# Row statistics on DVE, transposed x for blocks 2 to 4, and a normalization by chunks on POOL

## What was changed

The last three blocks of x_all are also passed in as x_t, already transposed, as 12 pairs of chunks of 128 x 1024. The row tiles of these blocks are still loaded, for the statistics alone, into two buffers (XR). DVE takes mean and variance of a tile; POOL computes the inverse deviation and copies both columns into 128 x 128 broadcasts (STAT_COLS). TensorE turns these into PSUM, eight transposes a block (turn_stats), and ACT copies the two banks into ROW_STATS. POOL then subtracts the mean and multiplies by the inverse deviation on each pair of chunks in SBUF (chunk_normed), in three buffers (XC). ACT and DVE make the high and low parts from there. The loads of row tiles 2 and later and of all chunks are issued by ACT. The four key jobs of block 2 become one walk over the contraction with all four banks open (project_keys). In `kernel`, the host lays out x_t from x_all.

```diff
...
@@ -151,6 +152,10 @@
         X = [w32(26240 + 1024 * i, 1024) for i in range(4)]
+        XR, XC = [X[3], w32(48944, 1024)], [x.rearrange("p (k t) -> p k t", k=2) for x in X[0:3]]
+        ROW_STATS = KT[:, 2:4, SEQ - BLK:SEQ]
+        stat_l = w32(48668, 16 * NL).rearrange("p (r n) -> p r n", r=NL)
+        STAT_COLS = [w32(at, 2 * P).rearrange("p (s n) -> p s n", s=2) for at in (47888, 48144, 48400, 1736)]
         W0, W1 = 30336, 38528
@@ -231,6 +236,8 @@
+        late_in, chunk_in = [x_in[3], wada_in[7]], wada_in[2:5]
+
         cond_in = wu_in
...
@@ -368,25 +377,26 @@
         V0 = JOBS.index(("v", 0, 0))
-        late = list(tiles_in(2))
+        late = list(tiles_in(2)) + list(tiles_in(3))
         ORDER += [("b", 0, 0)] + [("e", n, 0) for n in range(4)] + [("n", i, 0) for i in tiles_in(0)]
         ORDER += [("wsq", 0, 0), ("p", 4, 0), ("wsq", 0, 1), ("p", 5, 0), ("e", 4, 0), ("n", late[0], 0)]
         ORDER += [("t", 0, k) for k in range(4)] + [("p", 6, 0), ("e", 5, 0), ("wsc", 0, 0), ("whi", 0, 0), ("wlo", 0, 0)]
         ORDER += [("ohi", 0, 0), ("olo", 0, 0)]
-        ORDER += [("t", 0, k) for k in range(4, KD)] + [("p", 7, 0), ("e", 6, 0), ("hs", 0, 0), ("e", 7, 0)]
+        ORDER += [("t", 0, k) for k in range(4, KD)] + [("p", 7, 0), ("e", 6, 0), ("hs", 0, 0), ("e", 7, 0), ("lr", 2, 0), ("n", late[1], 0)]
         ORDER += [("p", n, 0) for n in range(JOBS_TO[1], V0)] + [("ohi", 1, 0), ("olo", 1, 0), ("whi", 0, 1), ("wlo", 0, 1)]
-        ORDER += [("p", V0, 0), ("wsq", 1, 0), ("wsq", 1, 1), ("n", late[1], 0), ("n", late[2], 0), ("e", V0, 0), ("p", Q0, 0)]
-        ORDER += [("wsc", 1, 0), ("whi", 1, 0), ("wlo", 1, 0), ("whi", 1, 1), ("wlo", 1, 1), ("n", late[3], 0)]
-        ORDER += [("p", n, 0) for n in range(Q0 + 1, U0)]
-        for i in range(4):
-            turns = [("t", 2, 2 * i), ("t", 2, 2 * i + 1)]
-            ORDER += [("p", U0 + i, 0)] + turns if i < 3 else turns + [("p", U0 + i, 0)]
+        ORDER += [("p", V0, 0), ("wsq", 1, 0), ("wsq", 1, 1), ("e", V0, 0), ("lr", 3, 0), ("lc", 0, 0), ("lc", 1, 0), ("lc", 2, 0), ("n", late[2], 0)]
+        ORDER += [("p", Q0, 0), ("n", late[3], 0), ("wsc", 1, 0), ("whi", 1, 0), ("wlo", 1, 0), ("lr", 4, 0), ("p", Q0 + 1, 0)]
+        ORDER += [("p", Q0 + 2, 0), ("rs", 2, 0), ("whi", 1, 1), ("wlo", 1, 1), ("lr", 5, 0), ("p", Q0 + 3, 0)]
+        ORDER += [("n", late[4], 0), ("n", late[5], 0), ("t", 2, 0), ("t", 2, 1), ("p", U0, 0), ("lc", 3, 0), ("lr", 6, 0)]
+        ORDER += [("t", 2, 2), ("t", 2, 3), ("lc", 4, 0), ("lr", 7, 0), ("p", U0 + 1, 0), ("n", late[6], 0), ("t", 2, 4), ("t", 2, 5)]
+        ORDER += [("p", U0 + 2, 0), ("lc", 5, 0), ("t", 2, 6), ("t", 2, 7), ("n", late[7], 0), ("p", U0 + 3, 0), ("lc", 6, 0)]
         PIECES = {2: [0, 0] + [1] * 6, 3: [1, 2, 1, 1, 2, 1, 1, 1], 4: [0] * 8}
+        CHUNK_AT = {(2, 5): 7, (2, 6): 8, (2, 7): 9, (3, 0): 10, (3, 5): 11}
         piece = 8
         for b in range(2, NB + 1):
             if b == 2:
-                ORDER += [("n", tiles_in(b + 1)[0], 0), ("pool", 0, 0)]
+                ORDER += [("pool", 0, 0), ("lr", 8, 0), ("lr", 9, 0)]
             for i in range(8):
@@ -394,8 +404,16 @@
                     piece += 1
-                if b < NB and i < 4 and (b, i) != (2, 0):
-                    ORDER.append(("n", tiles_in(b + 1)[i], 0))
+                if b == 2 and i < 4:
+                    ORDER.append(("n", tiles_in(NB)[i], 0))
+                    if i == 0:
+                        ORDER.append(("lr", 10, 0))
+                if (b, i) in ((2, 1), (3, 0)):
+                    ORDER.append(("rs", b + 1, 0))
+                if (b, i) == (2, 2):
+                    ORDER.append(("lr", 11, 0))
+                if (b, i) in CHUNK_AT:
+                    ORDER.append(("lc", CHUNK_AT[b, i], 0))
                 if b < NB and 4 <= i < 7:
...
@@ -551,10 +569,10 @@
                 sp.dma_start(W_Q[:, h].rearrange("p k n -> p (k n)"), w_in[:, at:at + 256 * KD]).then_inc(wq_in[h], 16)
-            load_x(tiles_in(2)[0])
+            sp.wait_ge(a_tr, KD)
+            sp.dma_start(XR[0], x_all[BLK:BLK + P, :]).then_inc(late_in[0], 16)
             sp.dma_start(W_U.rearrange("p k n -> p (k n)"), w_in[:, 0:KD * PW]).then_inc(wu_in, 16)
-            for i in tiles_in(2)[1:]:
-                load_x(i)
+            sp.dma_start(XR[1], x_all[BLK + P:BLK + 2 * P, :]).then_inc(late_in[1], 16)
@@ -566,11 +584,8 @@
                 more = sum(PIECES[b])
-                tiles = list(tiles_in(b + 1)) if b < NB else []
                 for i in range(more):
                     load_ada(piece + i)
-                    for _ in range(min(len(tiles), 4 if b == 2 else 1) if i else 0):
-                        load_x(tiles.pop(0))
                 piece += more
@@ -663,10 +678,33 @@
-            for i in range(NROW):
+            def chunk_normed(t):
+
+                pool.wait_ge(stats_set, 18 + 2 * (t // 4))
+                pool.wait_ge(chunk_in[t % 3], 16 * (t // 3 + 2))
+                x, (mean, scale) = XC[t % 3], [ROW_STATS[:, s:s + 1, :].to_broadcast([P, 2, BLK]) for s in range(2)]
+                own.step(pool.tensor_tensor(x, x, mean, ALU.subtract))
+                pool.tensor_tensor(x, x, scale, ALU.mult).then_inc(chunk_xhat, 1)
+
+            for i in range(NROW - NL):
                 pool.wait_ge(a_aggr, i + 1)
                 rstd(stat[:, i % 4], rows_of(i)).then_inc(a_rstd, 1)
-
+            for b in range(2, NB + 1):
+                for j, i in enumerate(tiles_in(b)):
+                    st = stat_l[:, i - NROW + NL]
+                    pool.wait_ge(a_aggr, i + 1)
+                    own.step(rstd(st, P))
+                    if b > 2:
+                        pool.wait_ge(stats_mm, 16 + b - 2)
+                    elif j == 0:
+
+                        pool.wait_ge(bias_set, 2)
+                    elif j == 3:
+
+                        pool.wait_ge(v_wlo, 4)
+                    pool.tensor_copy(STAT_COLS[j], st[:, 12:16:3].unsqueeze(2).to_broadcast([P, 2, P])).then_inc(a_rstd, 1)
+                for t in range(4 * (b - 2), 4 * (b - 1)):
+                    chunk_normed(t)
@@ -745,8 +783,13 @@
                 n = KD * place(blk) + k
-                src = ps[:, turn_bank(blk, k), :]
-                act.wait_ge(a_tr, n + 1)
+                if blk >= 2:
+                    t = 4 * (blk - 2) + k // 2
+                    src = XC[t % 3][:, k % 2, :]
+                    act.wait_ge(chunk_xhat, t + 1)
+                else:
+                    src = ps[:, turn_bank(blk, k), :]
+                    act.wait_ge(a_tr, n + 1)
                 if blk:
@@ -763,6 +806,27 @@
                                scale=mod_t[:, KD + k, 1:2], bias=mod_t[:, k, 1:2]).then_inc(a_full, 1)
+
+            def load_late(r):
+                act.wait_ge(a_aggr, NROW - NL + r - 1)
+                act.dma_start(XR[r % 2], x_all[BLK + P * r:BLK + P * (r + 1), :]).then_inc(late_in[r % 2], 16)
+
+            def load_chunk(t):
+                if t < 3:
+                    act.wait_ge(a_tr, 2 * KD)
+                else:
+                    act.wait_ge(a_lo, KD + 2 * (t - 2))
+                act.dma_start(XC[t % 3].rearrange("p k t -> p (k t)"), x_t[t]).then_inc(chunk_in[t % 3], 16)
+
+            def row_stats_copy(b):
+
+                act.wait_ge(stats_mm, 15 + b)
+                if b == 2:
+                    act.wait_ge(v_wlo, 4)
+                else:
+                    act.wait_ge(chunk_xhat, 4 * (b - 2))
+                for s in range(2):
+                    act.activation(ROW_STATS[:, s], ps[:, s, :], ACT.Identity).then_inc(stats_set, 1)
...
@@ -1104,6 +1174,10 @@
+            def late_stats(r):
+                v.wait_ge(late_in[r % 2], 16 * (r // 2 + 2))
+                stats(XR[r % 2], stat_l[:, r], P, a_aggr)
+
             def norm_x(i):
@@ -1264,7 +1338,8 @@
                 h = H[(blk + 1) % 2]
-                v.scalar_tensor_tensor(h[:, k, 1, :], ps[:, turn_bank(blk, k), :], mod_s[:, k, 0:1], h[:, k, 0, :], ALU.mult,
+                src = XC[(4 * (blk - 2) + k // 2) % 3][:, k % 2, :] if blk >= 2 else ps[:, turn_bank(blk, k), :]
+                v.scalar_tensor_tensor(h[:, k, 1, :], src, mod_s[:, k, 0:1], h[:, k, 0, :], ALU.mult,
                                        ALU.subtract).then_inc(a_lo, 1)
...
@@ -1785,9 +1862,8 @@
-                    b2, k2 = next(b for b in range(NB + 1) if place(b) == (n - 2) // KD), (n - 2) % KD
-                    if b2:
-                        pe.wait_ge(a_lo, KD * (b2 - 1) + k2 + 1)
+                    if k < 2:
+                        pe.wait_ge(a_lo, n - 1)
                     else:
@@ -1817,9 +1893,6 @@
                             own_norm(1)
-                        if p == U0 + 3 and k == 3:
-                            turn_x(2, 6)
-                            turn_x(2, 7)
                     mm.then_inc(proj_mm, 1)
@@ -1859,11 +1932,33 @@
                             turn_x(0, 4 * (p - 6) + chunk)
```

(69 more changed lines are left out.)

## The program it belongs to

```python
def layer_norm(x):
    xf = x.astype(jnp.float32)
    mu = jnp.mean(xf, axis=-1, keepdims=True)
    xc = xf - mu
    var = jnp.mean(xc * xc, axis=-1, keepdims=True)
    return xc * lax.rsqrt(var + LN_EPS)
...
h = (layer_norm(x) * (1.0 + sc1) + sh1).astype(dt)
proj = h @ w_in_l                       # [u | q | k | v], each 512 wide
```

## Where the time went without the edit

| what | us |
|---|---|
| time, median of 3 runs (range) | 617.85 (616.38 to 685.65) |
| time of the profiled execution | 613.75 |
| span of its slowest core, the one profiled | 612.0 |
| TensorE matmul busy, of the span | 557.9 |
| DVE, ACT, POOL busy, of the span | 386.4, 314.2, 123.9 |
| TensorE busy from 114 to 133 us (u jobs, turns of block 2) | 17.11 of 19 |
| TensorE busy from 133 to 190 us (block 2 and first key job of block 3) | 57.0 of 57 |
| TensorE busy from 190 to 221 us, 221 to 244 us (block 3) | 30.85 of 31, 22.50 of 23 |
| DMA share and rate from 133 to 190 us | 0.61, 202 GB/s |

### One profiled run, no edit

The page is one execution under the profiler, slowest core; times in us unless marked ns, Lnnn a source line. Parts: engine busy times, 40 slices in busy tenths (PEclk is TensorE's granted clock), DMA queues, the critical chain, the costliest instruction groups (busy, mean ns, idle before and its releaser), DMA issues.

```text
span 612.0 us, 11623 instructions; the slowest of 8 cores (604.5 to 612.0 us)
## 1 busy us (share of the span) xinstructions
PE 557.9 (91%) x4849; PEld 366.6 (60%) x4849; DVE 386.4 (63%) x705; ACT 314.2 (51%) x415; POOL 123.9 (20%) x178
## 2 busy tenths in 40 slices
PE   0789989799999999999889999988999998999993
PEld 0344446564454444444456656468788876988893
DVE  4375565623674434226599888886767689566666
ACT  0184575541231223140488673548789897287841
POOL 2000100000000100300287653211222232610002
PEclk9999999999999999999999999999999998999997
DMA  7997702347565858420720510448755550525201
GB/s 233 327 341 252 232 3 102 100 138 246 180 205 208 274 207 248 139 102 37 241 104 3 207 70 1 137 152 289 271 192 192 197 185 24 196 92 189 96 3 70
DMA packets 21116, 99.22 MB, mean 162 GB/s; under 512 B 3072, under 2 KB 4160, under 8 KB 13512
## 3 DMA queue, kind: packets, MB, share of 16 engines
q1 hardware_dynamic: 21064, 98.48, 47.6%
HBM read 88.27 MB, written 10.21 MB: 161 GB/s over the span
## 4 chain that ended last, share of the span: by engine, by line
PE 51%; DVE 15%; ACT 14%; DMA 10%; issue 6%; POOL 2%; SPq 1%; DVEq 0%; POOLq 0%; ACTq 0%
PE ps L1848 12%; PE ps L1846 10%; PE ps L2302 7%; DMA work<-w_ada 5%; DMA work<-w_gu 4%; ACT work L959 4%; DVE work L1462 4%; PE ps L2266 3%; PE ps L2178 3%; PE ps L1767 3%; PE ps L1795 2%; PE ps L2080 2%; PE ps L2093 2%; PE ps L2067 2%; PE ps L1817 2%
## 5 line engine op out<-in xcount | busy, mean ns | idle before, releaser
L2266 PE MATMUL ps<-work 128*128 128x260 f16 (+2 forms) x1296 | 122.2, 255 | 2.5 <-DVE work L1482 2.5
L2266 PEld LDWEIGHTS ps<-work 128*128 128x128 f16 x1296 | 106.0, 98 | 15.9 <-DVE work L1482 3.4
L1848 PE MATMUL ps<-work 128*128 128x512 f16 x384 | 87.6, 384 | 0.2 <-ACT work L803 0.2
L1846 PE MATMUL ps<-work 128*128 128x512 f16 x384 | 86.1, 379 | 1.7 <-DVE work L1267 1.6
L1462 DVE SCALAR_TENSOR_TENSOR work<-work,scl 128x2048 f16<-128x2048 f32 x22 | 56.2, 2555 | 19.1 <-ACT work L959 19.1
L1848 PEld LDWEIGHTS ps<-work 128*128 128x128 f16 x384 | 37.5, 99 | 43.6 <-issue 1.8
L1846 PEld LDWEIGHTS ps<-work 128*128 128x128 f16 x384 | 36.4, 98 | 45.0 <-DVE work L1284 2.4
L2302 PE MATMUL ps<-work 128*128 128x132 f16 (+2 forms) x792 | 62.1, 238 | 1.0 <-DVE work L1648 0.5
L2302 PEld LDWEIGHTS ps<-work 128*128 128x128 f16 x792 | 55.7, 97 | 5.9 <-DVE work L1648 1.0
L663 POOL TENSOR_TENSOR stat<-stat,small 128x1 f32<-128x1 f32 (+2 forms) x25 | 4.7, 189 | 226.2 <-DVE stat L1105 226.2
L949 ACT ACTIVATE work<-work 128x2048 f16<-128x2048 f32 x22 | 41.8, 1902 | 13.6 <-DMA work<-w_gu 13.6
(11 more groups left out here) (266 smaller groups left out, 834.0 us busy)
## 6 DMA issues: line engine op xcount, KB each, us to landing
work<-w_ada SPq DMA_DIRECT2D x24, 1024.0 KB, 8.2
work<-w_gu SPq DMA_DIRECT2D x22, 1024.0 KB, 5.3
work<-w_down SPq DMA_DIRECT2D x8, 1408.0 KB, 9.4
work<-x_all SPq DMA_DIRECT2D x16, 512.0 KB, 8.3
work<-w_in SPq DMA_DIRECT2D x2, 2048.0 KB, 23.0
kt_out<-work SPq DMA_DIRECT2D x4, 1024.0 KB, 9.7
v_out<-work SPq DMA_DIRECT2D x4, 1024.0 KB, 12.0
work<-w_o SPq DMA_DIRECT2D x1, 4096.0 KB, 16.3
```

The source lines that it names most:

```text
L1846: mm = pe.matmul(ps[:, bank, 0:BLK if b else TS], WKHL[:, wh, i, k, :], h[:, k, xh, :], **se)
L1848: mm = pe.matmul(ps[:, bank, :], h[:, k, xh, cols], WVHL[:, wh, k, :], **se)
L2266: mm = pe.matmul(ps[:, 2 * (u % 3) + w, cols], ghl(j)[:, wh, w, k, :], H2[:, k, xh, cols], start=(k == 0 and (wh, xh) == (0, 0)), stop=(k ...
```

## Timing with the edit

Change in run time: +2.2%.

The changed kernel takes 630.37 us (median of 4 runs, 629.6 to 631.75) beside 617.84 us for the kernel before. The ratio is 1.0218, with a 95% interval of 1.0203 to 1.0234: slower by 2.2%, where a gain of 0.8% was forecast, and outside the range of 607 to 621 us.

What follows compares the result with a forecast made beforehand. TensorE was taken as the bound, busy 57.0 of 57 us where the change acts. The terms 9 - 2.5 - 1.7 - 0.5 gave a gain of 4 to 5 us, so 613 us, range 607 to 621.

Steps and rivals of the forecast that it cites:

- TensorE is the bound and saves about 9 us by the turns: Blocks 2 to 4: 96 turning matmuls removed, about 12 us; three turnings of statistics added, 3.3 us; about 9 us saved.
- 2 to 3 us come back ahead of the u jobs: Before the fourth query job, TensorE waits for statistics of block 2's last row tile, loaded late by ACT; 2 to 3 us.
- The first pooling matmul waits 1.7 us for two copies on ACT: After block 4's statistics, the first pooling matmul waits for two more copies of 512 columns; about 1.7 us.
- A w_ada load costs up to 1 us: Block 3: a 6.67 us load beside a job and piece of about 6.3 us; up to 1 us waited.
- POOL needs 17.5 us of a block's 50, so no wait is expected: Each block: two POOL passes of 2.2 us a chunk, 17.5 us against TensorE's over 50 us; no wait.
- The strongest way to the other side: Block 2's keys wait 10 us or more if POOL's passes double or row loads land late; 625 us; slower by over 2%: 0.05.

## Afterwards

### Why the prediction was wrong

The main cause of the slower time is a line on ACT. ACT was given the loads of the row tiles and of the chunks, each behind a wait for DVE, and the evacuations of the last three u jobs stood behind them. TensorE lost 7.4 us of waits in the keys of block 2, ran steadily only 10.7 us after the keys could have begun, and had its clock at 0.50 from 133 to 143 us. With those evacuations put ahead of the loads, and nothing else changed, the ratio to the kernel before fell from 1.0218 to 1.0033, and the stretch from block 2's first key matmul to block 3's fell from 66.1 to 67.7 us to 56.0 to 57.7 on the eight cores (51.7 to 52.4 before the change). The second cause, smaller, is a backlog on DVE before block 3's keys, of 6.3 us.

The prediction, point by point:

- *TensorE is the bound and saves about 9 us by the turns, and 4 to 5 us are left of them.* Right, as far as it can be seen. The u jobs ended 4.2 us earlier. With both stalls out of the way (evacuations first, and POOL's passes replaced by powers of one column) the kernel ran at 0.9931 of before, a gain of 4.2 us of 613, and in the profiled execution, its fastest, the matmuls that follow block 4's last value job began at 286.4 us in place of 293.3.
- *2 to 3 us come back ahead of the u jobs, as TensorE waits for the statistics of block 2's last tile.* That didn't come: the turns of the statistics began at 108.95 us, with no idle time before them in the timeline. DVE no longer normalizes the tile in place, for which TensorE waited 1.4 us before, and the sum had not counted that in its favour.
- *The first pooling matmul waits 1.7 us for two copies on ACT.* It waited 1.3 us.
- *A w_ada load costs up to 1 us.* 1.0 us on the changed kernel's slowest core, up to 3.2 us on another, and 2.1 to 2.7 us where the first stall was gone; but in block 2, where two pieces now follow the four joined key jobs, and not in block 3.
- *POOL needs 17.5 us of a block's 50, so no wait is expected.* This is the step that failed: the waits ahead of the keys of blocks 2 and 3 were put at nothing, and they were 7.4 and 6.3 us. It compared POOL's own time with TensorE's and looked neither at the order on ACT, which now issues loads ahead of evacuations, nor at DVE beside POOL. The order on ACT made the larger wait: with POOL's passes replaced by powers of one column, and that order kept, TensorE still waited 6.3 us before block 2's keys. POOL's passes took 2.4 and 2.7 us in place of 2.2, which does no harm. But they doubled DVE's low parts (746 to 1416 ns), whose operand the change had moved from PSUM to SBUF; DVE fell behind, and TensorE stood 6.3 us before block 3's keys. With the pooling work moved behind the low parts, and the evacuations first, that stall went and the kernel took 0.9961 of before. The low parts, late by POOL and by a row tile that landed at 132.4 us, also held ACT at its loads, and through ACT the evacuations.
- *The strongest way to the other side: passes twice as long beside DVE, or row loads late, a wait of 10 us before block 2's keys, 625 us.* This is close to what happened in place and size, though the drawn-out side was DVE's: the tile did land late, and TensorE ran steadily 10.7 us late. It was given 5% and its last link, ACT's line, wasn't seen. The diff shows it: three `("lc", ...)` and two `("lr", ...)` between `("p", U0, 0)` and `("p", U0 + 3, 0)`, with their waits in `load_chunk` and `load_late`. The Trainium skill, "PSUM — Partial Sum Buffer", section "Engine vs sequencer instructions", calls ScalarE's queue strictly first in, first out; the trace agrees: an evacuation whose bank was full at 128.5 us began at 138.6.
- *The clock had no term in the sum.* It should have had one for every wait of some us. After 6.2 us without a matmul, 24 matmuls took 8.10 us in place of 5.29, at a granted clock of 0.50.

What isn't settled: in the changed kernel the clock was also lower between 440 and 600 us (0.88 to 0.98 by stretches of 20 us on the slowest core), where the program is the same. One such stretch on core 7, of the changed kernel and of the one with the evacuations first:

```profile
500.00:520.00 20.00, 20.00 (x167) 16.79 (x165) 14.98 (x32) 18.82 (x20) 6.10 (x6) 0.88 0.46 161
```

```profile
500.00:520.00 20.00, 18.01 (x162) 14.98 (x161) 16.35 (x29) 17.82 (x16) 4.07 (x6) 1.00 0.27 99
```

The large feed-forward group took 127.3 us, against 122.2 before the change and 120.2 with the evacuations first. In windows of 2 us the lower stretches turn out to be spells at 0.81 with 1.00 between them. The stalls can't be their only reason, as all eight cores had such spells before 110 us too (0.96 to 0.98 on average over the first 90 us), where no stall had come yet and the kernel with the evacuations first, doing the same work there, was granted 0.99 to 1.00. The two kernels ran at places where the kernel before takes 617.84 and 613.06 us; if it had the same spells at the first, its ratio to the changed kernel is hardly touched by them, but the clocks of those executions are not on record. The 10 us between the keys of block 2 and those of block 3 don't depend on it.

### What to carry to other kernels

A DMA issue with a wait in front of it, put into the queue of an engine that also empties PSUM, makes every evacuation behind it wait as well, here by ten us: for each such issue, write down what it waits for and which evacuation stands next, and put evacuations first. Before work is given to POOL, look at what DVE reads at that time: here operations on two SBUF operands were drawn out to the end of POOL's pass (up to 2.88 us in place of 0.74), one with its large operand in PSUM was not (0.75 us). Where that can't be avoided, order DVE's work so that what TensorE needs goes before what can wait. And before two profiles are compared, compare their clocks in a stretch that the change doesn't touch.

### What the runs showed of the hardware

- DVE beside POOL: 128x512 from two SBUF operands took 0.74 to 0.75 us alone, up to 2.88 us beside POOL; even an operation on 128x4 elements took 2.31 us in the run with the evacuations first (0.16 alone). With POOL's powers of one column beside it, the low part took 750 ns.
- A stop of 6.2 us brought the granted clock to 0.50, and it was 1.00 again some 6 us after the matmuls had resumed.
- A clock of 0.81 also comes in spells: in the changed kernel's profiled execution all eight cores had them, 4 to 9 us long on core 7 and up to 15 us on others, with 1.00 between them, from 40 to 43 us on; cores 0 and 1, 2 and 3, 4 and 5, 6 and 7 fell together.
- Cores can run for over 130 us at a granted clock of 0.81, in each of the ten windows of 2 us looked at, while others of the same chip are at 1.00; a job of 24 matmuls then takes 6.41 us in place of 5.29.
